# Cached keys and values move into two scans, and the sample states are spread over three merges

### What is the reference?

```python
def _mem_attention(q, k, v):
    b, L, _ = q.shape
    qh = q.reshape(b, L, ATT_HEADS, ATT_HEAD_DIM)
    s = jnp.einsum('blhd,bmhd->bhlm', qh, k).astype(jnp.float32) * (ATT_HEAD_DIM ** -0.5)
    p = jax.nn.softmax(s, axis=-1).astype(v.dtype)
    return jnp.einsum('bhlm,bmhd->blhd', p, v).reshape(b, L, ATT_WIDTH)

# _ssd_scan, the part on the states
    def step(h, inp):
        cd, st = inp
        return h * cd[..., None, None] + st, h
    h_final, h_prev = lax.scan(step, h0.astype(jnp.float32), ...)
    y_off = jnp.einsum('bcqgn,bcgrpn,bcqgr->bcqgrp', Cc, h_prev, jnp.exp(acs))

# _layer
    y_att = _mem_attention(q, mem_k, mem_v) * jax.nn.silu(z_att)
    merged = (gates[:, :, 0] * (y_pool @ w_pool_out) + gates[:, :, 1] * (y_ssd @ w_ssd_out)
              + gates[:, :, 2] * (y_att @ w_att_out))
    x_out = x + merged @ w_out

# a core's share of the sample inputs: state_ssm 16 x (4, 8, 64, 128); cache_mem_k and cache_mem_v 16 x (256, 4, 256)
```

### What was edited?

The 8 key slabs are taken in the scan of t = 2 and the 8 value slabs in the scan of t = 3, each in its place in the order of slabs. A slab's two halves are now worked in one step that fills one PSUM bank (32 small matmuls), drained by ScalarE for the keys and by VectorE for the values. The queries are converted by the DMA that loads them. The softmax over the sample's scores stands at the end of scan 2, and its result goes through DRAM to scan 3. The buffers of the sample's attention lie in parts of `ypool`, `yaT` and `ysT` that the prompt does not use at the time. The 64 states are spread: groups 0 and 1 in merge 1 (32 blocks, ring of five), group 2 in merge 2 (16, ring of five), group 3 in merge 3 (16, ring of nine), two blocks per pair of steps in merge 1 and one in the others. Two normalisations of the third tile's input sum their squares in two parts.

```diff
@@ -352,15 +354,15 @@
         slab_list.append((key, index))
 
 
-    CACHE = {1: {"P02": ("K0", "K1", "K2"), "G01": ("K3", "K4"), "P01a": ("K5", "K6"), "G10": ("K7",), "G12": ("V0",), "P12": ("V1", "V2"),
-                 "G11": ("V3", "V4"), "P11a": ("V5", "V6"), "": ("V7",)}}
+    CACHE = {t: {name: tuple(kv_ + str(m) for m in ms) for name, ms in (("QU0", (0, 1)), ("QU1", (2, 3)), ("X2", (4,)), ("QU2", (5, 6)), ("X3", (7,)))}
+             for t, kv_ in ((2, "K"), (3, "V"))}
     for t in range(5):
         for name in (SLABS[:-2] if t < 4 else ["P01a", "P01b", "P11a", "P11b"]) + [""]:
-            for x in CACHE.get(t, {}).get(name, ()):
-                slab((x[0], int(x[1:])), int(x[1:]))
             if not name:
                 break
             slab((name, t), 4 + SLABS.index(name))
+            for x in CACHE.get(t, {}).get(name, ()):
+                slab((x[0], int(x[1:])), int(x[1:]))
             if name == "BC0" and 0 < t < 4:
                 for cb in range(2):
                     slab(("O%d" % cb, t - 1), 4 + SLABS.index("O%d" % cb))
@@ -1411,6 +1423,23 @@
...
+        for m in cache_units(g, pos):
+            if t == 2:
+                pe_sK(e, m)
+            if t == 3:
+                pe_sV(e, m)
+
+    def act_cache(e, t, g, pos):
+        if t == 2:
+            for m in cache_units(g, pos):
+                act_sK(e, m)
+
+    def dve_cache(e, t, g, pos):
+        if t == 3:
+            for m in cache_units(g, pos):
+                dve_sV(e, m)
+
     def pe_slot(e, t, g, j):
         s = g * 4 + j
         pe_chunk(e, t, s)
@@ -1435,8 +1464,12 @@
                 pe_cb(e, t, g + 1)
             if t == 0:
                 pe_ride(e, "QU%d" % g)
+            pe_cache(e, t, g, 0)
+            if (t, g) == (2, 3):
+                pe_s_rows(e)
         elif j == 1 and g < 3:
             n = conv_group(g)
+            pe_cache(e, t, g, 1)
             pe_conv(e, t, n[0])
             pe_decay(e, t, s + 3, 0)
             pe_conv(e, t, n[1])
@@ -1445,11 +1478,14 @@
             pe_conv(e, t, n[2])
             pe_decay(e, t, s + 4, 0)
             pe_decay(e, t, s + 4, 1)
+            pe_cache(e, t, g, 2)
         elif j == 1:
             for c4 in range(4):
                 pe_gate(e, t, 0, 0, c4)
                 if c4 == 1:
                     pe_pT(e, t, g)
+            if t == 2:
+                pe_s_pT(e)
         elif j == 2:
             if t == 3 and g == 3:
                 pe_tgate(e, 0, 0)
@@ -1642,8 +1698,11 @@
                 pool_chead(e, t, n)
         elif j == 1:
             next_slab(e, "QU%d" % g, t)
+            pool_cache(e, t, g, 0)
+            pool_cache(e, t, g, 1)
             pool_window(e, t, g * 2)
         elif j == 2:
+            pool_cache(e, t, g, 2)
             if g < 3:
                 pool_chead(e, t, conv_group(g)[3])
             pool_window(e, t, g * 2 + 1)
@@ -1793,9 +1852,6 @@
         (kind, half, b, c) for half, b in ((0, 1), (1, 0), (1, 2), (1, 1)) for kind in ("g", "p") for c in range(4)]
 
 
-    EXTRA = {(1, 2 * m + 1): [("K", m)] for m in range(8)}
-    EXTRA.update({(1, 2 * m + 25): [("V", m)] for m in range(8)})
-
     def pe_merge(e, t):
         for n, (kind, half, b, c4) in enumerate(MERGE):
             if n == 10:
@@ -2160,6 +2207,11 @@
 
     sm = Sample()
 
+    GROUPS, FIRST = {1: (0, 1), 2: (2,), 3: (3,)}, {1: 0, 2: 32, 3: 48, 4: 64}
+
+    def merge_of(g):
+        return max(1, g)
+
     def arena_free(e, t):
 
         for what in ("yd", "st", "yo"):
@@ -2191,48 +2241,44 @@
...
-    def sp_sK_first(e):
-        arena_free(e, 1)
+    def pool_s_q(e):
+        e.wait_ge(*filled("p", 1, 0, 7))
         for g in range(4):
             e.wait_ge(*ride_out("QU%d" % g))
-            e.dma(sm.p32.a(g * 256, [1, 256]), spx("QU%d" % g, 0, 256)).then_inc(*mark("qT_in", by=16))
-
-    def dve_sK_first(e):
-        arena_free(e, 1)
+            e.dma(sm.qT.a(g * 256, [1, 256]), spx("QU%d" % g, 0, 256)).then_inc(*mark("qT_in", by=16))
+
+    def cache_units(g, pos):
+
+        return [m for m, at_ in enumerate(((0, 0), (0, 1), (1, 0), (1, 1), (1, 2), (2, 0), (2, 1), (2, 2))) if at_ == (g, pos)]
+
+    def pe_sK(e, m):
+        key, sk = ("ks", m), ("K", m)
+        b, room = claim(MMR, *key)
+        e.wait_ge(*room)
+        e.wait_ge(*slab_at(sk))
         e.wait_ge(*at("qT_in"))
-        e.cp(sm.qT.a(0), sm.p32.a(0)).then_inc(*mark("s_qT"))
-
-    def cache_at(name, n):
-
-        return (name, n // 2), n % 2 * 2048
-
-    def pe_sK(e, m):
-        key = ("ks", m)
-        b, room = claim(PX, *key)
-        e.wait_ge(*room)
-        sk, o = cache_at("K", m)
-        e.wait_ge(*slab_at(sk))
-        e.wait_ge(*at("s_qT"))
-        for h in range(4):
-            for mc in range(2):
-                for dc in range(2):
-                    i = e.mm(pf[b].a((h * 2 + mc) * 8, [1, 8]), slab_of(sk).a(o + (h * 2 + dc) * 256 + mc * 128, [1, 128]), sm.qT.a((h * 2 + dc) * 128 + m * 8, [1, 8]),
-                             h + mc + dc == 0, dc == 1, shared=True)
+        for sub in range(2):
+            for h in range(4):
+                for mc in range(2):
+                    for dc in range(2):
+                        i = e.mm(pf[b].a((h * 2 + mc) * 16 + sub * 8, [1, 8]), slab_of(sk).a(sub * 2048 + (h * 2 + dc) * 256 + mc * 128, [1, 128]),
+                                 sm.qT.a((h * 2 + dc) * 128 + m * 16 + sub * 8, [1, 8]), sub + h + mc + dc == 0, dc == 1, shared=True)
         i.then_inc(*full(*key))
         slab_end[sk] = key
 
-    def dve_sK(e, m):
+    def act_sK(e, m):
         key = ("ks", m)
-        e.wait_ge(*filled(*key))
-        e.cp(sm.sT.a(m * 8, [128, 8], [1, 8]), pf[bd.of(*key)].a(0, [8, 8], [1, 8])).then_inc(*free(*key))
+        e.wait_ge(*filled("p", 1, 1, 7))
+        e.wait_ge(*filled(*key))
+        e.act(sm.sT.a(m * 16, [128, 8], [1, 16]), pf[bd.of(*key)].a(0, [16, 8], [1, 16]), AF.Copy).then_inc(*free(*key))
...
@@ -2523,37 +2569,45 @@
...
+    def sp_pT_out(e):
+        e.wait_ge(*freed("spT"))
+        e.dma(spt_d.a(0), sm.pT.a(0)).then_inc(*mark("pT_out", by=16))
+
     def sp_sV_first(e):
 
-        e.wait_ge(*filled("ks", 15))
+        e.wait_ge(*at("pT_out"))
+        e.wait_ge(*filled("p", 2, 2, 7))
+        e.dma(sm.pTv.a(0), spt_d.a(0)).then_inc(*mark("pT_in", by=16))
+        e.wait_ge(*filled("p", 2, 1, 7))
...
-    def pe_sV(e, n):
-        key = ("vo", n)
-        b, room = claim(TX, *key)
+    def pe_sV(e, m):
+        key, sk = ("vo", m), ("V", m)
+        b, room = claim(MMR, *key)
         e.wait_ge(*room)
-        sk, o = cache_at("V", n)
         e.wait_ge(*slab_at(sk))
-        e.wait_ge(*freed("spT"))
-        for h in range(4):
-            for dc in range(2):
-                for mc in range(2):
-                    i = e.mm(pf[b].a((h * 2 + dc) * 8, [1, 8]), slab_of(sk).a(o + mc * 1024 + h * 256 + dc * 128, [1, 128]), sm.pT.a((h * 2 + mc) * 128 + n * 8, [1, 8]),
-                             h + dc + mc == 0, mc == 1, shared=True)
+        e.wait_ge(*at("pT_in"))
+        for sub in range(2):
+            for h in range(4):
+                for dc in range(2):
+                    for mc in range(2):
+                        i = e.mm(pf[b].a((h * 2 + dc) * 16 + sub * 8, [1, 8]), slab_of(sk).a(sub * 2048 + mc * 1024 + h * 256 + dc * 128, [1, 128]),
+                                 sm.pTv.a((h * 2 + mc) * 128 + m * 16 + sub * 8, [1, 8]), sub + h + dc + mc == 0, mc == 1, shared=True)
         i.then_inc(*full(*key))
         slab_end[sk] = key
 
-    def dve_sV(e, n):
-        key = ("vo", n)
+    def dve_sV(e, m):
+        key = ("vo", m)
         e.wait_ge(*at("sza_in"))
-        e.wait_ge(*filled(*key))
-        e.tt(sm.yaT.a(n * 8, [128, 8], [1, 8]), pf[bd.of(*key)].a(0, [8, 8], [1, 8]), sm.sza.a(n * 8, [128, 8], [1, 8]), ALU.mult).then_inc(*free(*key))
+        e.wait_ge(*filled("p", 2, 0, 7))
+        e.wait_ge(*filled(*key))
+        e.tt(sm.yaT.a(m * 16, [128, 8], [1, 16]), pf[bd.of(*key)].a(0, [16, 8], [1, 16]), sm.sza.a(m * 16, [128, 8], [1, 16]), ALU.mult).then_inc(*free(*key))
...
@@ -2821,7 +2878,8 @@
 
     def units(t, i):
 
-        return range((t - 2) * 32 + i * 2, (t - 2) * 32 + i * 2 + 2) if i < 16 else range(0)
+        per = len(GROUPS[t])
+        return range(FIRST[t] + i * per, FIRST[t] + (i + 1) * per) if i < 16 else range(0)
 
     def pe_place(e, t, i):
         if t == 0:
@@ -2835,25 +2893,14 @@
                 pe_s_in(e, i - 9)
             if i >= 17:
                 pe_sL_grp(e, i - 17)
-        elif t == 1:
-            if i < 8:
-                pe_sK(e, i * 2)
-                pe_sK(e, i * 2 + 1)
-            elif i == 9:
-                pe_s_rows(e)
-            elif i == 11:
-                pe_s_pT(e)
-            elif 12 <= i < 20:
-                pe_sV(e, i * 2 - 24)
-                pe_sV(e, i * 2 - 23)
         else:
             for n in units(t, i):
                 pe_sS(e, n)
-                if n % 32 == 17:
+                if n == 17:
```

(176 more changed lines are left out.)

34 lines of the change are left out of this document (12 added, 22 removed).

### Where does the old version spend its time?

One profiled execution on the slowest core, in us unless ns is written; L12 is line 12 of the kernel. 1 busy time (PEld: TensorE's weight loads), 2 busy tenths in 40 slices (PEclk: granted clock), 3 DMA queues, 4 the chain that ended last, 5 costly groups with the idle time before them and its releaser, 6 DMA issues.

```text
span 1744.4 us, 29848 instructions; the slowest of 8 cores (1723.0 to 1744.4 us)
## 1 busy us (share of the span) xinstructions
PE 1376.7 (79%) x8910; PEld 708.3 (41%) x9074; DVE 1018.8 (58%) x1634; ACT 795.1 (46%) x1559; POOL 552.8 (32%) x752
## 2 busy tenths in 40 slices
PE   2888989776787888658687888977787888989695
PEld 1444545333333444334343444433343444544343
DVE  3576776553576877413257887734457787735343
ACT  3565565341255665301135666522245666533211
POOL 4132344211423334301113334543313234454301
PEclk9999999988998999889899999998899999999897
DMA  9797978863589698489968254387757355367754
GB/s 193 132 176 135 152 136 152 169 197 123 150 173 145 117 139 146 122 166 242 214 184 170 51 103 90 97 287 225 257 144 160 60 97 98 110 209 242 252 183 167
DMA packets 73573, 277.46 MB, mean 159 GB/s; under 512 B 13882, under 2 KB 21050, under 8 KB 52154
## 3 DMA queue, kind: packets, MB, share of 16 engines
q0 software_dynamic: 26176, 187.25, 53.4%
q1 hardware_dynamic: 47242, 88.31, 15.9%
HBM read 360.37 MB, written 54.03 MB: 238 GB/s over the span
## 4 chain that ended last, share of the span: by engine, by line
PE 42%; DMA 25%; DVE 12%; issue 10%; ACT 6%; POOL 2%; SPq 2%; DVEq 1%; ACTq 0%; POOLq 0%; another core or an unknown queue 0%
PE psb L106 36%; DMA ssm_s<-s_h0n 6%; DMA slab<-wcat 5%; PE psb L105 4%; DVE cacc L134 3%; DMA slab<-wb 3%; PE psb L109 2%; DMA s_xin<-spx 2%; DMA s_h0n<-sts 2%; SPq L156 2%; DMA slab<-cv 2%; DVE MT L134 1%; DMA slab<-ck 1%; ACT E L121 1%; DMA s_p<-spx 1%
## 5 line engine op out<-in xcount | busy, mean ns | idle before, releaser
L106 PE MATMUL psb<-hT,slab 128*128 128x512 bf16 x2509 | 605.1, 391 | 49.1 <-DVE gtmp L134 20.0
L106 PEld LDWEIGHTS psb<-hT,slab 128*128 128x128 bf16 x2560 | 250.6, 100 | 336.2 <-issue 82.6
L134 DVE SCALAR_TENSOR_TENSOR cacc<-cext,cwT,cacc 128x512 f32<-128x512 f32 x288 | 238.3, 835 | 25.5 <-ACT cext L121 4.2
L124 POOL TENSOR_TENSOR xdd<-xdt,ecd 128x512 bf16<-128x512 bf16 x64 | 70.4, 1101 | 341.6 <-ACT hst_b L121 185.2
L106 PE MATMUL psb<-slab,hT 128*128 128x512 bf16 x504 | 134.3, 416 | 48.8 <-ACT chist L121 23.9
L121 ACT ACTIVATE gt<-psb 128x512 f32<-128x512 f32 x96 | 56.4, 596 | 199.1 <-PE psb L106 199.0
L134 DVE SCALAR_TENSOR_TENSOR MT<-E,CBm 128x512 bf16<-128x512 f32 x128 | 96.6, 771 | 65.2 <-ACT E L121 64.8
L106 PE MATMUL psb<-ysT,slab 128*128 128x512 bf16 x498 | 118.2, 393 | 5.0 <-DMA slab<-wb 3.8
L124 DVE TENSOR_TENSOR s_h0n<-s_h0n,psb 128x512 f32<-128x512 f32 x64 | 42.8, 684 | 103.8 <-POOL s_h0n L124 75.4
L124 POOL TENSOR_TENSOR s_h0n<-s_h0n,s_cdg 128x512 f32<-128x512 f32 x64 | 68.7, 1081 | 104.7 <-ACT s_h0b L121 104.6
L106 PEld LDWEIGHTS psb<-slab,hT 128*128 128x128 bf16 x512 | 51.7, 105 | 122.1 <-issue 80.0
(11 more groups left out here) (312 smaller groups left out, 2523.8 us busy)
## 6 DMA issues: line engine op xcount, KB each, us to landing
slab<-wcat POOLq DMA_DIRECT2D x84, 1024.0 KB, 13.1
slab<-wb POOLq DMA_DIRECT2D x62, 1024.0 KB, 8.1
wb<-wcat POOLq DMA_DIRECT2D x16, 1024.0 KB, 16.4
s_h0n<-sts SPq DMA_DIRECT2D x64, 256.0 KB, 5.2
ssm_s<-s_h0n SPq DMA_DIRECT2D x64, 256.0 KB, 5.9
xt<-xp SPq DMA_DIRECT2D x22, 512.0 KB, 8.7
slab<-ck POOLq DMA_DIRECT2D x8, 1024.0 KB, 12.4
slab<-cv POOLq DMA_DIRECT2D x8, 1024.0 KB, 13.2
```

Source lines behind the costliest of these rows:

```text
L106: return self.e.matmul(out, lhsT=lhsT, rhs=rhs, start=start, stop=stop)
L124: return Dry() if self.e is None else self.e.tensor_tensor(out=out, in0=in0, in1=in1, op=op)
L134: return Dry() if self.e is None else self.e.scalar_tensor_tensor(out=out, in0=in0, scalar=scalar, in1=in1, op0=op0, op1=op1)
```

### How fast was the old version?

| what | value |
|---|---|
| measured time, median of 3 | 1750.17 us (1746.35 to 1753.77) |
| profiled execution, its own time | 1745.94 us |
| its span, slowest core (others from 1723.0) | 1744.4 us |
| PE busy | 1376.7 us (79%) |
| DVE busy | 1018.8 us (58%) |
| ACT busy | 795.1 us (46%) |
| POOL busy | 552.8 us (32%) |
| slabs from the key cache, from the value cache | 8 and 8, 1024 KB each, 12.4 and 13.2 us to landing |
| loads and stores of state blocks | 64 and 64, 256 KB each, 5.2 and 5.9 us to landing |
| chain that ended last, largest shares | PE 42%, DMA 25%, DVE 12% |

### What did the forecast say?

Scans were taken as bound by TensorE's ordered chain, merges by what rides in them. Merges -10 - 35 - 30, moved matmuls +15 and slab waits +12 made -48 us, about 1702 us, range 1682 to 1732 us.

### Did it help?

Faster: a run takes 1.5% less time than it did.

The changed kernel takes 1724.75 us (median of 5 runs) where the kernel before takes 1748.51 us in the same series: a ratio of 0.9847, 95% interval 0.9819 to 0.9875. One run of the five, at 1796.41 us with one die at a granted clock of 0.83, is left out of the ratio. The profiled execution has a span of 1723.2 us on core 3; before it was 1744.4 us on core 6.

What follows compares the result with a forecast made beforehand.

Steps and rivals of the forecast that it cites:

- The scans' bound: Scans: bound by TensorE's ordered chain, PE busy 177.70 of 212 us in the third tile's scan, DMA engines only 0.51.
- Waits for the added slabs: Scans of tiles three and four: 8 more slabs each in the ring of four, 6 us of waits allowed per scan.
- The moved matmuls: Scans of tiles three and four: each pays 7.7 us for the key or value matmuls moved into it.
- the sum: Whole kernel: -10 - 35 - 30 for the merges, + 15 + 12 for the scans, giving -48 us.
- The merges: Second tile's merge 10 us less, taking the third's 169 us; third tile's 35 us less; last one 30 us less.
- the thinner load of merges 2 and 3: Third tile's and last merge, 16 states each: 11 us less PE work each, waits 24 and about 19 us less.
- The strongest way to the other side: Scans: 16 slabs cost 3.6 us each, 58 us; second tile's merge stays 179 us, others give half; near 1790 us.

### Why the direction was right and the gain half of the forecast

The forecast was 1702 us, 48 us less; measured were 24 us less by the medians and 27 us by the ratio. The kernel is faster because the merges lost 87 us on the slowest core and the scans took back only 66. **The main cause of the missing half is that 16 more slabs pass through the four-buffer ring in the two scans and are handed to the DMA late.** GpSimd issues them at fixed points of its own program, often behind updates that wait for VectorE and ScalarE, and two or three at a time. With some of these loads issued earlier in GpSimd's program, and nothing else changed, the kernel took 1691.59 us (0.9664 of the kernel before, against 0.9847); with the cache slabs left out altogether it took 1680.08 us (0.9608). So the slabs cost about 42 us, and 32 of them come back by issuing earlier. The same earlier issue in the kernel before, which has no cache slabs in its scans, gained nothing: cores 0 to 3 took 1735.4 us against 1734.8.

- **The scans' bound.** The forecast said that TensorE's chain sets the scans. PE is indeed busy 178.70 of 213 us in scan 2 before. After the change it waits 39.1 and 31.9 us for slabs in the two scans, so a second limit, the filling of the ring, joined the first.
- **Waits for the added slabs: the step that failed.** The forecast allowed 6 us of waits per scan, "since the DMA engines have room there". Measured were 33.7 and 26.6 us more than before (39.1 - 5.4, 31.9 - 5.3), and 26.5 and 25.2 us more in the mean of the eight cores. A part took the place of waits that had been there anyway: those for ScalarE's `chist` fell from 12.4 to 1.0 us in scan 2. With the moved work the scans grew by 37.7 and 28.7 us in all. The room was real: the DMA share is 0.66 in the changed scan. But a DMA share says how much could be moved, not when a load is asked for. In one case in scan 2 the load of a key slab went out at 1014.66 us, well over ten us after its buffer was free, behind an 11.90 us and a 5.38 us wait of GpSimd, and it landed at 1026. Cutting the cache loads to an eighth of their bytes gave 1696.77 us, about 25 of the 42 us back, where the earlier issue gave 32 back with every byte moved. The two are not separate shares: a burst of full slabs that starts late ends later still, and either edit shortens the same waits.
- **Why GpSimd has to issue them.** The trace has all slab loads issued by GpSimd, on its software queue, and the key and value slabs come from float32 tensors into bf16 tiles. The Trainium skill says in "DMA: Bandwidth & Descriptors", section "SWDGE vs HWDGE vs iDMA", that a cast during a DMA is only possible from GpSimd. By that rule the loads can't simply be given to an idle queue; no run here tried it.
- **The moved matmuls.** Forecast 7.7 us per scan; their group measures 7.6 us busy. That size was right. The sample's softmax, which moved into scan 2, was not in the sum. With no cache slabs at all scan 2 was still 15.6 us and scan 3 4.7 us longer than before on the slowest cores, 9.8 and 7.8 us in the mean of the eight. That is 18 to 20 us for matmuls, evictions and softmax together, against 15 in the sum; the softmax is a small miss.
- **The merges.** Forecast were 10, 35 and 30 us less; measured 20.8, 35.9 and 30.5 us. The second and third were right in mechanism: the wait for the cast of a state fell from 23.5 to 4.7 us in merge 2, and PE's busy time fell by 12.2 and 10.8 us where 11 were forecast. Their sizes fit less well in the mean of the eight cores, 40 and 25 us, but the sum does. Merge 1 gave twice the forecast. It had been equated with the old merge 2 through stretches of 179 and 169 us that began after the merge's first gates; cut at the same event both times, merge 1 took 204.1 and merge 2 183.3 us, and the changed merge 1 takes just that, 183.3 us.
- **Which half of the change pays.** The forecast gave 65 of its 75 us in the merges to the thinner load of merges 2 and 3. With the caches moved but the states left in merges 2 and 3, 32 in each, the kernel took 1730.17 us (0.9901), which is two thirds of the gain by the ratios. Merge 1 without any riders takes 121.4 us; 32 states there cost 62 us, and merges 2 and 3 give 65 us for them. Spreading the states mostly moves time between merges; it is worth 3 us by the stages and 9 us by the ratios. What pays is taking the keys and values out of merge 1: 82.7 us there. The forecast counted their matmuls and PE's idle time before them, 55.8 us. The rest is 11.2 us of waits for the merge's own weight slabs and some 15 us of PE time at a granted clock of 0.86, where the bare merge has 1.00.
- **The strongest way to the other side.** In this case each of the 16 added slabs keeps PE waiting 3.6 us, 58 us in all. The slowest cores show 60.3 us more waits, the mean of the cores 51.7 us. So near a number is luck: the 3.6 us were 28.8 / 8, but 11.0 of those 28.8 us were a wait for the conversion of the queries, and waits for key slabs were 17.7 us, or 2.2 us each. In the changed scans only two of eight cache slabs in each keep PE waiting, 34.0 us together, and the other waits are for weight slabs behind them in the ring. It did not turn the result, because merge 1 gave 20.8 us, where that case had nothing, and the other two gave 66.4 us, where it had half of what was forecast.

### What carries over to other kernels?

Before loads are moved into a stage with DMA time to spare, look at the queue that issues them: when does a buffer come free, at what point of the issuing engine's program is the next load, and what does that engine wait for just ahead of it. If the issue can stand directly behind the event that frees the buffer, one load at a time, the spare DMA time can be had. Here that step alone was worth about 32 us, on top of the 27 us of the change. Work spread evenly over stages pays only for the waits that it ends, so price a stage without its riders before counting the spread as a gain.

### What did the runs show of the hardware that was not expected?

A wait for a slab costs more than its length. While PE stood for the key slab its granted clock fell, and it was still low when the work resumed:

```profile
core 3: us, PE busy (x) PEld busy (x) DVE busy (x) ACT busy (x) POOL busy (x), PEclk, DMA share, GB/s
...
1018.00:1026.00 8.00, 0.00 (x0) 0.00 (x0) 3.53 (x4) 1.00 (x3) 1.74 (x2) 0.57 1.06 170
1026.00:1033.00 7.00, 5.62 (x64) 3.76 (x65) 3.34 (x5) 3.62 (x7) 2.19 (x3) 0.76 1.02 169
1033.00:1045.00 12.00, 10.12 (x61) 4.65 (x59) 9.55 (x15) 5.29 (x11) 4.90 (x8) 1.00 0.99 168
```

A stretch at 0.57 lies mostly at the lower of the two levels, 1.2 GHz, and one at 1.00 wholly at the upper, 2.4 GHz. Over scan 2 the mean was 0.98 before and 0.93 after on the slowest cores, 0.94 to 0.98 and 0.91 to 0.95 over all eight. Eight matmuls of 512 columns that followed another wait for a slab took 3.13 us, where the same group otherwise takes 1.89:

```profile
1008.46 3.13 PE L106 MATMUL psb<-hT,slab 128*128 128x512 bf16 x8 [3.01 <-DMA slab<-wcat]
```

The Trainium skill, "TensorE: Matmul & The Clock Gate", section "Part 1: The HAM clock gate", has the same two levels, the lower one after idle time. The trace agrees, with 0.57 while PE idled for 8 us and 1.00 from 1033 us on.

The full DMA share of 0.99 to 1.06 in these rows goes with only 168 to 170 GB/s while slabs are converted from float32. In a merge without riders, whose weight slabs come from bf16 copies, a share of 0.58 went with 180 GB/s. An estimate from these rows: a slab of 1 MB takes about 6.2 us (1.05 MB / 169 GB/s), so three handed over together need some 19 us for the last one. The chain of waits of this trace has 20.8 and 22.2 us for the third of three (start, length):

```profile
987.48 20.84 DMA slab<-wcat
...
1015.76 22.24 DMA slab<-wcat
```
